# A diffusion trunk layer with product-key experts: requests of weights and rows moved, and the conversions of the expert tables placed anew

### What does this kernel compute?

```python
def trunk_layer(x, mods, lw, attend, h0_f, h0_b):
    sh1, sc1, ga1, sh2, sc2, ga2 = mods
    h = modulated_norm(x, g_mix, sh1, sc1)
    q, k, v, xr, yg = mixer_inputs(h, w_in, conv_w, conv_b)
    o_att = attend(q, k, v, attn_sink)
    o_rnn, hf, hb = rglru_mixer(xr, yg, ..., h0_f, h0_b)
    mix = jnp.concatenate([o_att, o_rnn.astype(o_att.dtype)], axis=-1)
    x = x + ga1 * jnp.einsum('bsm,md->bsd', mix, w_out)
    h2 = modulated_norm(x, g_ffn, sh2, sc2)
    x = x + ga2 * peer(h2, pq, psk, pu, pv)

def peer(h, w_query, sub_keys, u_tab, v_tab):     # 8 heads, 128 x 128 experts, top 16
    ...
        q = jnp.einsum('td,dhq->thq', xb, w_query)
        ...                                        # two top-16 lists, their best 16 sums: eid
        g = jax.nn.softmax(best, axis=-1)
        u = jnp.take(u_tab, eid, axis=0)
        act = jax.nn.gelu(jnp.einsum('td,thkd->thk', xb, u).astype(jnp.float32))
        vv = jnp.take(v_tab, eid, axis=0)
        return jnp.einsum('thk,thkd->td', (g * act).astype(vv.dtype), vv)
```

### Which lines change?

Four more conversions are requested in the mixer, none in the routing of group 0, twelve in the first pass, where the request of each is placed 13 half steps behind the one before it. The modulation rows of the second norm are requested in the mixer's second pass. The first two query weights of a group are requested eight blocks ahead of their place and not three. The places of the query tiles move two half steps back, those of the transpose and of the copy behind it also, and the top lists and one-hot products by one or two.

```diff
-AT_QUERY = lambda c: 28 + 4 * c
-
-AT_TOP = lambda k, step: (97, 114, 150, 186)[k] + (step if k == 0 else 2 * step)
-AT_HOT = lambda k, b: (115, 151, 187, 223)[k] + (b * 36 // 16 if k < 3 else b * 19 // 16)
+AT_QUERY = lambda c: 30 + 4 * c
+
+AT_TOP = lambda k, step: (99, 116, 151, 186)[k] + (step if k == 0 else 2 * step)
+AT_HOT = lambda k, b: (117, 152, 187, 223)[k] + (b * 35 // 16 if k < 3 else b * 19 // 16)
...
-ROUTE_CONV = 12
-PASS_CONV = 4
-AT_CONV = lambda i: 30 + 40 * i
+ROUTE_CONV = 0
+PASS_CONV = 12
+AT_CONV = lambda i: 6 + 13 * i
...
-            CONV_AT += [("pv", (s, it)) for it in (0, 3, 6)]
+            CONV_AT += [("pv", (s, it)) for it in (0, 2, 4, 6, 8)]
...
                     for tl in range(NXT, 8):
                         load_x(1, tl)
+                    S.wait_ge(sp, "xn", (1, 7))
+                    sp_load_mods(0, "B", ga=False)
                     S.wait_ge(sp, "rnn_t")
...
-            sp_load_mods(0, "B")
+            sp_load_mods(0, "B", pro=False)
...
-            wq_at = {AT_QUERY(c) // 2 - 3: c for c in range(16)}
+            wq_at = {AT_QUERY(c) // 2 - (3 if c >= 2 else 8): c for c in range(16)}
...
-                yield AT_NORM(k) + 7
+                yield AT_NORM(k) + 9
...
-                yield AT_NORM(k) + 8
+                yield AT_NORM(k) + 10
```

### Where does the old version spend its time?

How to read it: one execution, slowest core, us unless ns; L and a number is a source line. 1 busy time by engine, 2 the same in 40 slices (tenths; PEclk the granted TensorE clock), 3 DMA queues, 4 the chain that set the end, 5 groups by cost and what they waited for, 6 DMA issues and landing times.

```text
span 3332.1 us, 45211 instructions; the slowest of 8 cores (3300.0 to 3332.1 us)
## 1 busy us (share of the span) xinstructions
PE 2587.3 (78%) x13117; PEld 1202.5 (36%) x13117; DVE 1988.0 (60%) x5481; ACT 1126.0 (34%) x1793; POOL 70.9 (2%) x118
## 2 busy tenths in 40 slices
PE   8364656572333659999988999997999999899996
PEld 1122222231122324444443444453444444344442
DVE  0223535454988426888855788884678886433223
ACT  0244342532234412244543234444224443311111
POOL 0100000001000000000000000000000000000000
PEclk9687778676655779999999999998999999999998
DMA  9888957649997795567775557677556677666662
GB/s 284 183 112 115 144 113 84 79 120 182 110 155 150 206 179 182 171 203 214 227 220 180 178 167 215 214 228 209 181 168 193 204 226 228 196 191 191 191 191 89
DMA packets 427986, 588.91 MB, mean 177 GB/s; under 512 B 17834, under 2 KB 283722, under 8 KB 419298
## 3 DMA queue, kind: packets, MB, share of 16 engines
q1 hardware_dynamic: 372980, 412.89, 41.7%
q0 software_dynamic: 45552, 106.01, 22.5%
q10 hardware_dynamic: 9216, 67.11, 5.8%
HBM read 580.21 MB, written 156.30 MB: 221 GB/s over the span
## 4 chain that ended last, share of the span: by engine, by line
PE 56%; DVE 16%; DMA 12%; issue 9%; ACT 5%; SPq 1%; DVEq 1%; POOL 0%; ACTq 0%; POOLq 0%
PE pp_psU L1230 21%; PE pp_psV L1244 20%; PE pp_psR L1177 3%; PE pp_psW L1211 3%; PE pp_psP L497 2%; DMA gate_scr<-sb_Wst 2%; PE pp_psG L597 2%; DVE sb_hotB L1525 2%; DVE sb_hotB L1528 2%; PE pp_psP L257 2%; DMA sb_xf<-x_scr 2%; DMA sb_wm<-w_mod 2%; DMA sb_U<-uv_scr 1%; DMA sb_wq<-wq_scr 1%; DMA sb_rg_g<-xp 1%
## 5 line engine op out<-in xcount | busy, mean ns | idle before, releaser
L1230 PE MATMUL pp_psU<-sb_h2T,sb_U 128*128 128x512 bf16 x4096 | 991.0, 386 | 25.2 <-DMA sb_U<-uv_scr 19.6
L1244 PE MATMUL pp_psV<-sb_V,sb_P 128*128 128x512 bf16 x4096 | 978.3, 382 | 29.0 <-DVE sb_acc L1552 15.1
L1340 ACT ACTIVATE sb_gl<-pp_psU 128x512 bf16<-128x512 f32 x512 | 304.6, 597 | 1089.1 <-PE pp_psU L1230 1088.7
L1244 PEld LDWEIGHTS pp_psV<-sb_V,sb_P 128*128 128x128 bf16 x4096 | 399.1, 98 | 502.9 <-issue 51.2
L1230 PEld LDWEIGHTS pp_psU<-sb_h2T,sb_U 128*128 128x128 bf16 x4096 | 399.1, 99 | 488.9 <-issue 56.9
L1552 DVE TENSOR_TENSOR sb_acc<-pp_psV,sb_acc 128x512 f32<-128x512 f32 x480 | 329.4, 686 | 382.9 <-PE pp_psV L1244 380.0
L1327 ACT ACTIVATE sb_Wst<-pp_psW 128x512 bf16<-128x512 f32 x512 | 277.4, 595 | 255.1 <-PE pp_psW L1211 205.1
L1211 PE MATMUL pp_psW<-sb_hotA,sb_hotB 128*128 128x128 bf16 x2048 | 184.5, 239 | 172.3 <-DVE sb_hotB L1528 124.7
L1538 DVE TENSOR_TENSOR sb_P<-sb_gl,sb_Wc 128x1024 bf16<-128x1024 bf16 x256 | 176.1, 688 | 221.5 <-ACT sb_gl L1340 207.3
L1211 PEld LDWEIGHTS pp_psW<-sb_hotA,sb_hotB 128*128 128x128 bf16 x2048 | 148.2, 106 | 248.3 <-issue 216.8
L1525 DVE TENSOR_TENSOR sb_hotB<-sb_iota,sb_ijgT 128x1024 bf16<-128x1024 bf16 x256 | 174.3, 681 | 20.9 <-ACT sb_ijgT L1317 10.5
(11 more groups left out here) (193 smaller groups left out, 2308.7 us busy)
## 6 DMA issues: line engine op xcount, KB each, us to landing
sb_U<-uv_scr SPq DMA_DIRECT2D x512, 256.0 KB, 4.5
sb_V<-uv_scr SPq DMA_DIRECT2D x128, 1024.0 KB, 5.8
gate_scr<-sb_Wst ACTq DMA_DIRECT2D x64, 1024.0 KB, 5.2
sb_Wc<-gate_scr SPq DMA_DIRECT2D x64, 1024.0 KB, 9.3
uv_scr<-peer_ut POOLq DMA_DIRECT2D x16, 2048.0 KB, 44.3
uv_scr<-peer_v POOLq DMA_DIRECT2D x16, 2048.0 KB, 61.8
sb_wm<-w_mod SPq DMA_DIRECT2D x24, 1024.0 KB, 14.9
sb_wq<-wq_scr SPq DMA_DIRECT2D x48, 256.0 KB, 5.5
```

Of the source, the lines that this page charges most:

```text
L1230: mm = pe.matmul(psU[n % 2][:], lhsT=U[n % 4][:, kc, :], rhs=h2T[g % 2][:, kc, :], start=(kc == 0), stop=(kc == KC - 1))
L1244: mm = pe.matmul(psV[n % 2][:], lhsT=P[ch % 2][:, b, k * 128:(k + 1) * 128], rhs=V[(2 * ch + cols) % 3][:, b, :], start=(b == 0), stop=(b ...
L1340: S.then_inc(act.activation(out=gl[n // 2 % 2][:, n % 2, :], in_=psU[n % 2][:], func=AF.Gelu_apprx_tanh), "gelu", n)
```

### How long did it take before?

| | us |
|---|---|
| runs | 3558.74, 3333.12, 3602.11 |
| profiled execution, its own time | 3333.26 |
| its span, slowest core (core 2) | 3332.1 |
| spans of the eight cores | 3300.0 to 3332.1 |

### What did the forecast say?

Bounds: dependent chains in the mixer, VectorE in group 0's routing, TensorE in the expert pass unless loads come late. Sum: 3333 + 114 - 25 - 8 - 10 + 10 = 3414 us, 8 times in 10 between 3345 and 3480.

### Faster or slower?

Slower: a run takes 5.3% more time than it did.

The changed kernel took 3511.35 us at the least where the kernel before took 3333.12, the ratio of their executions being 1.0532 with a 95% interval of 1.0486 to 1.0577: slower by 5.3%. The profiled executions took 3511.35 and 3333.26 us, with spans of 3510.3 (core 1) and 3332.1 us (core 2).

What follows compares the result with a forecast made beforehand.

Steps and rivals of the forecast that it cites:

- That the conversions start together: First pass: all twelve conversions start together near the tenth block and keep the DMA engines full for about 300 us.
- The loss of the first pass: First pass: 30 blocks in 300 us where 130 would do, a loss of 170 us, 114 more than before.
- The mixer: Mixer: four more conversions cost an estimated 10 us.
- What comes back in the routing: Routing of group 0 and second norm: 25 us back without the twelve conversions, 8 us from earlier rows.
- the lost competition: Routing of group 0: gate stores without its twelve conversions; at most 26 us to be had, 25 taken.
- the earlier rows: Second norm: earlier rows take a 15.85 us load off the chain, but other rows come then too: 8 us.
- The argument that VectorE, 90% busy, sets the pace: Routing of group 0: VectorE, busy 89.61 to 92.61 of each 100 us, leaves at most 26 us to gain.
- The earlier query weights: Earlier request of the first query weights: shortens one wait of 36.79 us, 10 us back.

### Why was the prediction wrong?

The changed kernel took 3511.35 us against 3333.12, 5.3% slower; the prediction said slower, 3414 us within 3345 to 3480. The direction and the main mechanism, conversions that take the DMA engines from the loads of the first pass, stood. But the loss of that pass and that of the mixer were put too low, every return too high, and one cost was left out. The main cause of the outcome is the eight conversions more in the first pass: with eight of the twelve put back into the routing of group 0 that pass fell from 766.8 to 630.3 us. That is 136.5 of the 186 us by which the last store came later (mean of the cores; the slowest core lost 178 us). Stage times are of one profiled execution each, and the same program of the mixer spread over 7 us in four of them.

- **That the conversions start together: right.** The prediction read from the request times that nothing in a conversion's code holds it. All twelve were requested by 1173.9 us, and the DMA engines were full from 1150 to 1450 us. With a wait for the block at each one's place the kernel took 3458.96 us, 52 less, and the first pass 67.7 us less: the row they stood in was about a third of the 199 us that twelve cost.
- **The loss of the first pass: mis-sized, the step that failed most.** The prediction took the rate seen with four in flight, ten blocks per 100 us, for 300 us, and got 114 us more than before. That rate did not last: behind a row of twelve 12 blocks came through in the first 100 us and only 11 in the next 200, 23 and not 30. The seven blocks, at 4.35 us, are the 30 us that this term lacked. One conversion cost 16.6 us with twelve (766.8 less the 567.5 us of a pass with none, by 12), 15.7 with four and 11.0 with twelve paced; the sum had 14. The moved conversions make 136.5 us, the pass as a whole 147.7. While conversions were in flight SyncE spent up to 44 us on one request, which takes 0.32 us otherwise, and requested no U in that time. In the kernel before, with four conversions in the pass, a request over 20 us came once (33.68 us, core 2), with twelve in a row four times (44.44, 43.96, 27.71 and 22.83 us, core 1), and TensorE's waits for query weights went from 31.6 to 93.3 us. How much of the loss is the shared engines and how much the held requests was not separated.
- **The mixer: mis-sized.** Four more conversions were put at 10 us. With all but the conversions' places equal, 20 in the mixer in place of 16 ended it at 780.3 us and not 746.5, 34 us later. The latent rows waited behind the conversions of the context pass: 43.21 us for one tile on core 2, 15.18 before. With two of the conversions moved from the context pass to the latent one it was 16.02 us, and the mixer ended 18.1 us earlier, at 755.5; the time then came back in the landing of the mixer's last store. The DMA engines had been 0.59 busy between 400 and 500 us before, which did not price that wait.
- **What comes back in the routing: overstated.** The prediction took 25 us for the lost competition and 8 us for the earlier rows; the routing became 13.6 us shorter. Twelve conversions in it cost 10.3 us (348.9 us with them, 338.6 without). The earlier rows and query weights alone, in the kernel before, made it 5.2 us shorter and the mixer 4.4 us longer, so that nothing of the 8 us is seen. The argument that VectorE, 90% busy, sets the pace was right, and stronger than it was used: most of the 65 us of gate stores on the chain ran beside VectorE's work.
- **The earlier query weights: nothing.** 10 us were taken for the shortened wait. The moved requests alone left the first pass at 622.1 us (before: 619.1): on core 2 TensorE's wait for query weights fell from 31.6 to 23.1 us, and its wait for U rose from 19.6 to 42.5. With the DMA engines full, an earlier request of one load delayed another.
- **The moved places of transposes, queries, lists and products: not in the sum at all.** With the conversions in their old places the second and third pass still took 1136.3 us; with the places put back too, 1116.6. With 5.8 us in the first pass they cost some 20 to 25 us. In the second pass they took away TensorE's wait of 14.8 us for the normed rows, and its wait for VectorE's sums of the second layer went from 3.4 to 23.6 us; all its waits together grew by 10.0 us there and by 10.3 in the third. Which of the moved places does it was not tried.

The sum by what was measured: 33.7 in the mixer, -13.6 in the routing, 147.7 in the first pass and 18.5 in the next two make 186 us, where the prediction had 81. The first pass makes 34 of the 105 us between them, the mixer 24, the returns of the routing and the second norm 19, the passes behind the first 18, the query weights 10. On who gets the engines, the Trainium skill (DMA: Bandwidth & Descriptors, section "Queues, rings and completion order") says that each DMA engine takes turns between the queues that have work, packet by packet. The traces are in line with it in that the loads neither stop nor keep their rate beside conversions, 7.7 to 10 blocks per 100 us in place of 23; the turns themselves are not seen in them.

### What carries over to other kernels?

Place bulk transfers by the stage that has no other use for the DMA engines, and leave them where a busy compute engine sets the pace: a conversion cost 0.9 us in the routing (a mean of twelve) and 16.6 us in the first pass. Where the engines are full, moving one load's request forward takes its time from another load. A place in the program of an engine that waits for nothing is no pacing; look at the start times of the requests, then add a wait, and see that the spacing leaves room for the rest: at one conversion every 13 half steps the pass still lost 11.0 us to each. A share of DMA time below one does not price a transfer that a chain waits for; its landing time does.

### What did the runs show of the hardware?

With conversions in flight, SyncE's own requests were held. Its timeline in the changed kernel, core 1 (start, length of the request):

```profile
1187.65 0.32 SPq L1105 DMA_DIRECT2D sb_wq<-wq_scr  x1
...
1224.48 43.96 SPq L1105 DMA_DIRECT2D sb_wq<-wq_scr  x1
...
1286.21 27.71 SPq L1043 DMA_DIRECT2D sb_U<-uv_scr  x1
...
1362.75 44.44 SPq L1105 DMA_DIRECT2D sb_wq<-wq_scr  x1
...
1422.28 22.83 SPq L1043 DMA_DIRECT2D sb_U<-uv_scr  x1
```

These four requests took 138.94 us together, and those behind them, on the same engine, waited. It takes no row of twelve: on core 2 the longest single request in the first pass was 33.68 us in the kernel before (a load of U) and 42.27 us with 20, 8 and 4 conversions in the mixer, the routing and the pass (query weights), with four in the pass in both. It was 23.59 us with twelve paced and 48.46 with twelve in a row, and with none in the pass no request of query weights took over 3.66 us, none of U over 7.06. With twelve conversions in flight in the routing of the kernel before, when SyncE had nothing to request, none of the stores of gates that ScalarE requested took over 0.34 us: conversions in flight do not by themselves hold a request of every engine. What a held request waits for inside is not shown by these traces, and it was not tried whether the loads, requested by another engine, would have passed.
